# A two-layer hybrid-attention block on one core: in four attention steps the second head's probabilities are transposed ahead of the output product

## What was changed

In steps up to the seventh (`n < 8`) the second head's transposition is issued ahead of the output product; from step 8 on the order is as before. In steps 1 to 3 no output product is issued, so the order differs in steps 4 to 7 alone, in both layers. The number and shape of the instructions stay as they were, and so does the order on the other engines.

```diff
@@ -1026,10 +1026,12 @@
                         pe.wait_ge(prep, prep_at(l, "ck"))
                         doubled("ks", krd, 0)
                         doubled("kw", krd, 2)
+                    if n - 1 < NU and n < 8:
+                        turn_probs(l, n - 1, 1)
                     for k in range(KD):
                         if n in MIX_AT[k]:
                             mix_out(l, k, MIX_AT[k].index(n), len(MIX_AT[k]))
-                    if n - 1 < NU:
+                    if n - 1 < NU and n >= 8:
                         turn_probs(l, n - 1, 1)
```

## The program it belongs to

```python
def causal_attention(q, k, v):          # one of the three kinds; the others mask and gate differently
    ...
        s = jnp.einsum('bqhd,bkhd->bhqk', qi, k).astype(jnp.float32) * scale
        s = jnp.where(k_pos[None, :] <= q_pos[:, None], s, NEG_INF)
        p = jax.nn.softmax(s, axis=-1).astype(v.dtype)
        return jnp.einsum('bhqk,bkhd->bqhd', p, v)

def hybrid_mixer(...):
    ...
    o_c = gates[..., 0:1] * o_cmp + gates[..., 1:2] * o_slc + gates[..., 2:3] * o_win
    o = jnp.concatenate([o_a.reshape(b, t, -1), o_b.reshape(b, t, -1), o_c.reshape(b, t, -1)], axis=-1)
    return o @ w_out

    # reference, per layer
    h = h + 0.5 * g1 * swiglu(u, ffn_w_in[l, 0], ffn_w_out[l, 0])
    h = h + g2 * hybrid_mixer(u, ...)
    h = h + 0.5 * g3 * swiglu(u, ffn_w_in[l, 1], ffn_w_out[l, 1])
```

## Where the time went without the edit

| | |
|---|---|
| time, median of 3 runs | 1144.07 us (1143.56 to 1145.52) |
| the profiled execution, its own time | 1145.4 us |
| its span in the profile | 1143.5 us |
| TensorE busy (matmuls) | 1093.8 us, 96% |
| VectorE busy | 820.6 us, 72% |
| ScalarE busy | 481.1 us, 42% |
| granted TensorE clock, mean | 0.993 |
| chain that ended last, by engine | PE 86%, DVE 6%, DMA 4%, ACT 2%, issue 1% |
| transpositions of probabilities, L859 | 144, of 272 to 273 ns each |

### One profiled run, no edit

The page is one execution under the profiler, slowest core; times in us unless marked ns, Lnnn a source line. Parts: engine busy times, 40 slices in busy tenths (PEclk is TensorE's granted clock), DMA queues, the critical chain, the costliest instruction groups (busy, mean ns, idle before and its releaser), DMA issues.

```text
span 1143.5 us, 13655 instructions
## 1 busy us (share of the span) xinstructions
PE 1093.8 (96%) x5157; PEld 822.3 (72%) x5157; DVE 820.6 (72%) x1516; ACT 481.1 (42%) x850; POOL 12.0 (1%) x30
## 2 busy tenths in 40 slices
PE   5999999999979999999999999999988899999998
PEld 1688888765456588888878888886545667888887
DVE  1776997777488785886676789876748787656644
ACT  2543343222367563343434443432225566433431
POOL 4000000000000000000000000000000000000000
PEclk9999999999989999999999999999999999999999
DMA  9899997665422179896439999945473122776631
GB/s 361 275 374 362 381 377 274 198 154 147 161 72 75 38 256 327 304 326 202 147 111 367 346 377 383 352 148 193 85 259 99 37 75 83 268 260 226 211 111 74
DMA packets 153461, 253.70 MB, mean 222 GB/s; under 512 B 9638, under 2 KB 128052, under 8 KB 145204
## 3 DMA queue, kind: packets, MB, share of 16 engines
q1 hardware_dynamic: 152692, 251.53, 64.0%
q10 hardware_dynamic: 704, 1.30, 0.3%
HBM read 251.76 MB, written 1.05 MB: 221 GB/s over the span
## 4 chain that ended last, share of the span: by engine, by line
PE 86%; DVE 6%; DMA 4%; ACT 2%; issue 1%; SPq 0%; DVEq 0%; ACTq 0%
PE ps L675 11%; PE ps L673 11%; PE ps L674 11%; PE ps L825 11%; PE ps L703 7%; PE ps L707 7%; PE ps L705 7%; DMA ada<-in_ada_w_dram 3%; PE ps L848 2%; DMA wide<-in_w_in_dram 2%; PE ps L685 2%; PE ps L859 1%; PE ps L654 1%; PE ps L652 1%; PE ps L653 1%
## 5 line engine op out<-in xcount | busy, mean ns | idle before, releaser
L673 PE MATMUL ps<-wh,uh 128*128 128x512 f32 x576 | 227.3, 395 | 0.0
L675 PE MATMUL ps<-wlo,uh 128*128 128x512 f32 x576 | 224.6, 390 | 0.0
L674 PE MATMUL ps<-wh,ul 128*128 128x512 f32 x576 | 224.3, 389 | 0.0
L1566 DVE TENSOR_TENSOR wlo<-wide,wh 128x1024 fp32r<-128x1024 f32 x176 | 207.5, 1220 | 16.9 <-ACT wh L1141 15.5
L1141 ACT CAST wh<-wide 128x1024 fp32r<-128x1024 f32 x176 | 175.9, 1049 | 17.0 <-DMA wide<-in_ffn_w_in_dram 16.8
L1213 ACT ACTIVATE fs<-ps 128x512 f32<-128x512 f32 x40 | 24.0, 599 | 282.8 <-PE ps L675 273.7
L825 PE MATMUL ps<-wide,u 128*128 128x512 f32 (+2 forms) x320 | 126.2, 553 | 3.7 <-DMA wide<-in_w_in_dram 3.5
L703 PE MATMUL ps<-th,fh 128*128 128x512 f32 x320 | 128.2, 400 | 0.0
L1721 DVE TENSOR_TENSOR fa<-fs,ps 128x512 f32<-128x512 f32 x40 | 27.5, 688 | 139.0 <-ACT fs L1213 138.5
L707 PE MATMUL ps<-tlo,fh 128*128 128x512 f32 x320 | 125.0, 390 | 0.0
L705 PE MATMUL ps<-th,fl 128*128 128x512 f32 x320 | 124.6, 389 | 0.0
(11 more groups left out here) (331 smaller groups left out, 1400.0 us busy)
## 6 DMA issues: line engine op xcount, KB each, us to landing
wide<-in_ffn_w_in_dram SPq DMA_DIRECT2D x176, 512.0 KB, 6.4
ada<-in_ada_w_dram SPq DMA_DIRECT2D x60, 1024.0 KB, 7.3
tall<-in_ffn_w_out_dram SPq DMA_DIRECT2D x44, 1024.0 KB, 5.4
wide<-in_w_in_dram SPq DMA_DIRECT2D x14, 1024.0 KB, 7.8
tall<-in_w_out_dram SPq DMA_DIRECT2D x8, 1024.0 KB, 7.9
ada<-in_ada_w_dram SPq DMA_DIRECT2D x16, 512.0 KB, 5.8
wide<-in_c_cmp_w_dram SPq DMA_DIRECT2D x4, 1024.0 KB, 10.4
wide<-in_w_in_dram SPq DMA_DIRECT2D x4, 832.0 KB, 7.9
```

What stands on the lines that cost most here:

```text
L673: mm(o, uh[:, k, rows_], wh[:, hsl, :, k, :], start=(k == 0), stop=False, skip_group_check=True)
L674: mm(o, ul[:, k, rows_], wh[:, hsl, :, k, :], start=False, stop=False, skip_group_check=True)
L675: i = mm(o, uh[:, k, rows_], wlo[:, s, :, k, :], start=False, stop=(k == KD - 1), skip_group_check=True)
L1566: tt(wlo[:, n % 2, :, ks, :], raw, wh[:, (n + 1) % 2, :, ks, :].bitcast(F32), ALU.subtract)\
```

## Measured

Slower: a run takes 0.6% more time than it did.

The kernel with the change took 1153.20 us (median of 6 runs, 1151.81 to 1153.85) against 1145.78 us (6 runs, 1143.56 to 1148.85) for the kernel before: by the medians 7.4 us more. The measured ratio is 1.006, with an interval of 1.0043 to 1.0077, which is about 6.9 us (4.9 to 8.8).

A forecast was written before the change was run, and what follows sets the result against it. TensorE was taken to set the pace in steps 4 to 7. Steps 4 to 8 summed as 0.46 + 1.25 + 1.25 + 0.6 - 0.3 = 3.3 us in each layer, 6.5 in both: 1151 us, range 1147 to 1155.

The forecast's parts named there:

- TensorE sets the pace in these steps: Steps 4 to 7: TensorE runs nearly without a gap, VectorE waits for its scores, and nothing behind absorbs the loss.
- The copy reaches TensorE about 3.25 us after the scores: Steps 5 and 6: second transposition waits for ScalarE's first-head copy; 6.5 us from scores to scores instead of 5.23.
- Step 7: Estimated to add 0.6 us in each layer, the values being longer and the first transposition later.
- Step 8: Gives back up to 0.3 us in each layer, as its values no longer wait for the second copy.
- The prediction's rival of a faster kernel: Copies taken sooner, new waits vanish, four waits of 0.33 us saved in each layer, giving 1141.4 us; faster 0.03.
- steps 4 to 6: Forecast to add 0.46 us in step 4 and 1.25 us each in steps 5 and 6, in each layer.
- A further stretch at the lower clock: After the longer gaps, a lower clock could add a few us.

## Looking back

### Why the prediction was right, and where its terms were off

The main cause is one wait. The second head's transposition writes the same PSUM bank as the first head's and so must wait until ScalarE has copied the first out. Before the change the output product of the same step, 12 matmuls that take some 2.8 us together at the full clock, ran in that time. With the change TensorE comes to the second transposition with nothing in between and stands idle for 0.93, 0.93 and 0.66 us in steps 5 to 7, and 0.43 us longer than before in step 4 (2.62 us for the copy, where it had waited 2.19 for another one). That adds 3.44 us to each layer. With the second head's probabilities in a bank of their own and the order of the change kept, the kernel took 1145.31 us, ratio 0.9989 to the kernel before (0.9977 to 1.0002); with the change as it is, 1153.20 us, ratio 1.006 (1.0043 to 1.0077).

*TensorE sets the pace in these steps, so the idle time is added in full.* This held. Steps 5 and 6 grew by 1.10 and 1.12 us, step 7 by 0.84, step 4 by 0.38; the sum of 3.44 us stood unchanged at the scores of step 8 (4.92 us late, 1.48 of them from ahead of step 4) and at the warm-up matmuls behind the mixer (4.92 us late). VectorE's four waits for the scores of steps 5 to 8 grew from 5.43 to 8.89 us, by as much as the steps, and it gave nothing back.

*The copy reaches TensorE about 3.25 us after the scores, which makes 1.2 to 1.3 us in steps 5 and 6.* The mechanism was right and the size a little high: the second transposition began 3.13 us after the scores (350.18 to 353.31), because TensorE followed the end of the copy after 0.15 us and not after 0.26. The 0.26 had been read at the values, which, as shown below, did not wait for the copy. A better row stood in the trace of the kernel before, in step 3 of the first layer, where no product lies between the two transpositions. There the copy ends at 330.41 and TensorE goes on 0.15 us later, after a wait of 1.00 us, much as in the changed steps:

```profile
329.96 0.45 ACT L1316 COPY acc<-ps 128x384 f32<-128x384 f32 x1
...
330.56 0.52 PE L859 MATMUL ps<-cst,acc 128*128 128x128 f32 x3 [1.00 <-ACT acc L1316]
```

*Step 7 was put at 0.6 us, without a working.* This was too low: step 7 grew by 0.84. ScalarE had finished the exponentials before the first transposition there and waited for it, so the step shows the bare way through the bank: the two transpositions start 1.20 us apart (359.33 to 360.53). Worked out as step 6 was, the kernel before would have given about 1.0: its copy in step 7 ends at 356.31, and with 0.26 us to the reader, 0.42 for the transposition and 2.84 for the product the next scores come at 359.83 instead of 358.81.

```profile
355.83 0.48 ACT L1316 COPY sq<-ps 128x384 f32<-128x384 f32 x1 [0.76 <-PE ps L859]
```

*Step 8 was to give back up to 0.3 us, as its values would no longer wait for the second copy.* This term failed: step 8 gave back 0.00 (3.84 us in both kernels). The 0.33 us of idle time, which the trace of the kernel before puts down to that copy in step 7, was not the copy's. After the change the copy ends at 354.42, the values start at 357.38, and the same 0.33 us is there, now put down to no wait (issue); from the scores to the values it is 0.85 us in both kernels (358.81 to 359.66 before, 363.73 to 364.58 after, in step 8). In the kernel before, too, the same 0.33 us stands ahead of the values of steps 6 and 8 and is put down to no wait there:

```profile
348.08 0.13 PEld L882 LDWEIGHTS ps<-sq,acc 128*64 128x64 f32 x1 [0.33 <-issue]
...
359.66 0.13 PEld L882 LDWEIGHTS ps<-sq,acc 128*64 128x64 f32 x1 [0.33 <-issue]
```

It is also idle time of the weight loader alone: by the profile the matmuls of the scores still run in it (352.45 + 0.93 is 353.38, and the values start at 353.30). So these rows gave no ground for a saving, and none came. The prediction's rival of a faster kernel, four such waits saved in each layer, had no foundation for the same reason: with the second head in another bank the waits for the copy were gone, and steps 5 to 7 lasted 5.22, 5.23 and 6.37 us, as before the change (5.22, 5.23 and 6.36).

The errors nearly cancelled, and that the sum came so close is in part luck: steps 4 to 6 were put 0.36 us too high in each layer, steps 7 and 8 0.54 too low, so that 3.3 us were forecast and 3.44 came, 6.5 and 6.9 in all. The predicted time of 1151 us lies 2.2 under the measured 1153.2, most of it because the kernel before ran at 1145.78 us in the larger set of runs and not at 1144.07.

*A further stretch at the lower clock was held possible.* It played no part: from the first transposition of step 4 to the scores of step 8 the granted clock was 0.93 before and 0.94 after, and from there to step 4 of the second layer 0.99 in both.

What remains of the wait when ScalarE takes the copy at once was measured as well. With the copy ahead of the next exponentials the two transpositions of steps 5 and 6 still start 1.20 us apart (1.47 with the change; with two banks all six 128x128 blocks run in 0.87 us), and the kernel took 1150.29 us, ratio 1.0036 (1.0024 to 1.0048). So in steps 5 and 6 the exponentials ahead of the copy were the smaller part (0.27 us), and the round trip through the one bank the larger. The kernel makes the two engines take turns in that bank, since both heads' probabilities go to the same 384 columns of it. The Trainium skill, page "PSUM — Partial Sum Buffer", section "PSUM bank collisions raise a hardware error", says that two engines may not access one bank in the same 32 partitions at once, whichever columns they touch; by that rule a free stretch of columns in the first bank would not have removed the wait; that was not tried, and no run here shows such a collision. Nor is there room for it in this kernel, which declares its banks with 512 columns. The run with another bank agrees with the rule but does not test it.

### What to carry to other kernels

A long block of independent matmuls between two uses of one PSUM bank is doing work even when nothing depends on its place: it hides the copy out of the bank. Before moving an instruction ahead of it, count from the start of one use of the bank to the earliest start of the next (here 1.20 us at best, where two banks took both sets in 0.63 us, from the first transposition to the product behind the second) and ask what runs in that time; if the move is wanted, give the second use a bank that is free then, which here won the loss back and no more that could be told from the noise. Look also for a place where the kernel already does without the filler: here step 3 had the wait, with its price. And before counting a short idle stretch as saved, look whether it is idle time of the engine that sets the pace, and whether the same stretch stands in places where its supposed releaser was long done.

### What was not expected of the hardware

Going once through a bank, from the start of three transpositions of 128x128 to the start of the next three in the same bank, took 1.20 us though ScalarE was waiting for it: 0.58 until the copy started, 0.48 for the copy of 384 columns, 0.14 until TensorE went on (344.12, 344.70, 345.18 and 345.32 us in step 5, with the copy put ahead of the exponentials). The 0.33 us of the weight loader ahead of the values stood in both kernels whether or not the copy was recent, so there the releaser that the trace inferred was not what ended the idle time.
